# A hybrid attention and recurrent layer on eight cores: one gate group a step later, key rows copied ahead of two convolutions, softmax in interleaved blocks

### Which function is being tuned?

```python
h = rmsnorm(x, norm_g)
q, k, v, f_logit, z_attn, x_lru, z_lru = split(h @ w_in)      # 8 heads of 128; LRU width 1024
c = cumsum(log_sigmoid(f_logit + b_f))                        # per head
s = q @ k.T * 128**-0.5 + c[t] - c[s]; causal; p = softmax(s)
attn = rmsnorm(p @ v) * silu(z_attn)
u = causal_depthwise_conv4(x_lru) + conv_b
r, i = sigmoid(u @ w_r + b_r), sigmoid(u @ w_i + b_i)         # 8 blocks of 128 channels
a = exp(-8 * r * softplus(-lam))
h_t = a_t * h_(t-1) + sqrt(1 - a_t**2) * i_t * u_t            # scan over the tokens
lru = rmsnorm(h) * silu(z_lru)
out = rmsnorm(x + concat(attn, lru) @ w_out, final_norm_g)
```

### What was edited?

Three places are changed. The gates of tile 3 go from behind the own steps of x step 3 to behind x step 4, ahead of that step's own steps, and the turning of `zq` follows those own steps; ScalarE's copy of the turned q comes one unit later in its order. ScalarE begins the convolution of tile 6 behind its copy of key rows 0 and that of tile 7 behind its copy of key rows 1, where before both began behind copy 0. VectorE's part of the softmax goes block by block with two blocks interleaved, each step of a block waiting on a semaphore of that block, where before each step was done for all four blocks; block 0, which is added up from two halves, is read last of the four and no longer first.

```diff
@@ @@
+        block_read = [sem(f"block_read_{j}") for j in range(TT)]
+        block_shifted = [sem(f"block_shifted_{j}") for j in range(TT)]
+        block_capped = [sem(f"block_capped_{j}") for j in range(TT)]
@@ -509,20 +512,20 @@
                                               fold_f[:], start=True, stop=True)
                     mm.then_inc(f_turned, 1)
                 if s == 4:
+                    gate(3, 0, 6)
+                    gate(3, 1, 7)
+                for kind, i in OWN_B[s]:
+                    own_step(kind, i, 4 if kind == "Q" else 5)
+                if s == 4:
                     pe.wait_ge(q_copied, 1)
                     pe.wait_ge(gate_read, 2 * GROUP)
                     turn(zq, 7, q_turned)
-                for kind, i in OWN_B[s]:
-                    own_step(kind, i, 4 if kind == "Q" else 5)
                 if s == 1:
                     pe.wait_ge(sp_neg, 1)
                     gate(0, 0, 6)
                     gate(0, 1, 7)
-                if s == 3:
-                    gate(3, 0, 6)
-                    gate(3, 1, 7)
                 if s == 5:
                     pe.wait_ge(q_ready, 1)
@@ -710,7 +713,8 @@
             for i in range(PROBS_AFTER):
                 if i == NH:
-                    pe.wait_ge(scores_read, 1)
+                    for j in range(TT):
+                        pe.wait_ge(block_read[j], 1)
                 out_step("OL", i)
             turn_probs()
             for i in range(PROBS_AFTER, OL_EARLY):
@@ -897,7 +901,7 @@
                     copy_rows(("Q", 15), 4, q_copied, rstd_q)
                 if (kind, i) == ("gA", 0):
                     u_hi(0)
-                if (kind, i) == ("ZL", 7):
+                if (kind, i) == ("ZL", 8):
                     act.wait_ge(q_turned, 1)
                     activate(by_rows(q_all[:]), turned(7), ACT.Copy).then_inc(q_ready, 1)
                 if (kind, i) == ("Q", 15):
@@ -936,9 +940,8 @@
                     qk_hi_part(i)
                     if i == 2 or i == 4:
                         u_hi(GROUP + i - 1)
-                if (kind, i) == ("KT", 0):
-                    begin_u(6)
-                    begin_u(7)
+                if (kind, i) in (("KT", 0), ("KT", 1)):
+                    begin_u(6 + i)
                 if (kind, i) == ("ZA", 0):
                     u_hi(GROUP)
@@ -1305,6 +1308,35 @@
             def row(j):
                 return probs[:, TRI[j]:TRI[j] + (j + 1) * P]
+            def read_scores(j):
+                b, at = score_at[j]
+                n = (j + 1) * P
+                if j == 0:
+                    nc.vector.tensor_copy(row(0), bank[:, b, at:at + P]).then_inc(first_read, 1)
+                    dve.wait_ge(first_read, 1)
+                    step(nc.vector.tensor_tensor(row(0), bank[:, b, at + P:at + 2 * P], row(0), ALU.add))
+                nc.vector.tensor_tensor(row(j), row(0) if j == 0 else bank[:, b, at:at + n], rstd_x[:, 0:n], ALU.mult
+                                        ).then_inc(block_read[j], 1)
+            def shift_scores(j):
+                dve.wait_ge(block_read[j], 1)
+                nc.vector.scalar_tensor_tensor(out=row(j), in0=row(j), scalar=neg_cq[:, j:j + 1],
+                                               in1=bias[:, 0:(j + 1) * P], op0=ALU.subtract, op1=ALU.add
+                                               ).then_inc(block_shifted[j], 1)
+            def cap_scores(j):
+                dve.wait_ge(block_shifted[j], 1)
+                last = row(j)[:, j * P:(j + 1) * P]
+                nc.vector.tensor_tensor(last, last, cap[:], ALU.min).then_inc(block_capped[j], 1)
+            def max_scores(j):
+                dve.wait_ge(block_capped[j], 1)
+                nc.vector.tensor_reduce(neg_max[:, j:j + 1], row(j), AX_X, ALU.max, negate=True).then_inc(maxed, 1)
             def qk_lo_part(k):
                 dve.wait_ge(qk_hi_ready, k + 1)
@@ -1420,30 +1452,23 @@
                     group_rstd(L_summed, L_var, L_std, 3, rstd_L)
                 if (kind, i) == ("ZA", 15):
                     dve.wait_ge(scores_done, 1)
-                    b, at = score_at[0]
-                    nc.vector.tensor_copy(row(0), bank[:, b, at:at + P]).then_inc(first_read, 1)
-                    for j in (3, 2, 1):
-                        b, at = score_at[j]
-                        n = (j + 1) * P
-                        nc.vector.tensor_tensor(row(j), bank[:, b, at:at + n], rstd_x[:, 0:n], ALU.mult)
-                    dve.wait_ge(first_read, 1)
-                    b, at = score_at[0]
-                    step(nc.vector.tensor_tensor(row(0), bank[:, b, at + P:at + 2 * P], row(0), ALU.add))
-                    nc.vector.tensor_tensor(row(0), row(0), rstd_x[:, 0:P], ALU.mult).then_inc(scores_read, 1)
-                    dve.wait_ge(scores_read, 1)
-                    for j in (3, 2, 1, 0):
-                        ins = nc.vector.scalar_tensor_tensor(
-                            out=row(j), in0=row(j), scalar=neg_cq[:, j:j + 1], in1=bias[:, 0:(j + 1) * P],
-                            op0=ALU.subtract, op1=ALU.add)
-                    step(ins)
-                    for j in (3, 2, 1, 0):
-                        last = row(j)[:, j * P:(j + 1) * P]
-                        ins = nc.vector.tensor_tensor(last, last, cap[:], ALU.min)
-                    step(ins)
-                    for j in (3, 2, 1, 0):
-                        nc.vector.tensor_reduce(neg_max[:, j:j + 1], row(j), AX_X, ALU.max, negate=True
-                                                ).then_inc(maxed, 1)
+                    read_scores(3)
+                    read_scores(2)
+                    shift_scores(3)
+                    read_scores(1)
+                    cap_scores(3)
+                    shift_scores(2)
+                    max_scores(3)
+                    cap_scores(2)
+                    read_scores(0)
+                    shift_scores(1)
+                    max_scores(2)
+                    cap_scores(1)
+                    shift_scores(0)
+                    max_scores(1)
+                    cap_scores(0)
+                    max_scores(0)
                 if (kind, i) == ("OL", 1):
                     dve.wait_ge(exp_done, TT)
                     step(nc.vector.reciprocal(row_inv[:], row_sum[:]))
```

### Where does the old version spend its time?

One profiled execution on the slowest core, in us unless ns is written; L12 is line 12 of the kernel. 1 busy time (PEld: TensorE's weight loads), 2 busy tenths in 40 slices (PEclk: granted clock), 3 DMA queues, 4 the chain that ended last, 5 costly groups with the idle time before them and its releaser, 6 DMA issues.

```text
span 312.5 us, 4330 instructions; the slowest of 8 cores (309.7 to 312.5 us)
## 1 busy us (share of the span) xinstructions
PE 292.5 (94%) x1684; PEld 198.4 (64%) x1684; DVE 147.1 (47%) x201; ACT 139.6 (45%) x224; POOL 97.0 (31%) x77
## 2 busy tenths in 40 slices
PE   0699999999999989999999999999899999999991
PEld 0586666654676657666466877777734998998331
DVE  0667533337951911598688304458387332120202
ACT  2846642325207337911664476653436643443002
POOL 5267344400362526697016323186000000000010
PEclk9999999999999999999999999999999999999998
DMA  5999757988298365666799997879799999999932
GB/s 100 341 309 311 299 202 269 296 249 264 69 268 232 93 221 195 201 201 201 214 295 321 352 275 217 273 272 265 209 299 276 357 331 306 300 339 337 340 149 67
DMA packets 23540, 79.04 MB, mean 253 GB/s; under 512 B 2784, under 2 KB 2912, under 8 KB 23520
## 3 DMA queue, kind: packets, MB, share of 16 engines
q1 hardware_dynamic: 22768, 77.34, 77.8%
q10 hardware_dynamic: 752, 1.43, 1.8%
HBM read 78.24 MB, written 0.52 MB: 252 GB/s over the span
## 4 chain that ended last, share of the span: by engine, by line
PE 87%; DVE 6%; DMA 3%; ACT 2%; issue 1%; SPq 0%; ACTq 0%; DVEq 0%
PE bank L417 16%; PE bank L418 14%; PE bank L419 14%; PE bank L449 13%; PE bank L703 6%; PE bank L692 5%; PE bank L559 4%; DMA raw_ring<-in_XA 3%; PE bank L571 3%; PE bank L603 2%; PE bank L605 2%; PE bank L606 2%; PE bank L493 1%; DVE h_own L1287 1%; PE bank L494 1%; DVE u L1281 1%
## 5 line engine op out<-in xcount | busy, mean ns | idle before, releaser
L417 PE MATMUL bank<-xT,w_hl_ring 128*128 128x512 f32 x128 | 52.4, 409 | 10.5 <-DVE w_hl_ring L1182 10.5
L418 PE MATMUL bank<-xT,w_hl_ring 128*128 128x512 f32 x128 | 50.9, 398 | 0.0
L419 PE MATMUL bank<-xT,w_hl_ring 128*128 128x512 f32 x128 | 50.8, 397 | 0.0
L449 PE MATMUL bank<-raw_ring,own_g 128*64 128x512 f32 x164 | 40.1, 601 | 0.0
L417 PEld LDWEIGHTS bank<-xT,w_hl_ring 128*128 128x128 f32 x128 | 24.7, 193 | 23.7 <-DVE w_hl_ring L1182 10.5
L1070 POOL TENSOR_TENSOR u_hl<-u,u_hl 128x512 fp32r<-128x512 f32 x8 | 16.3, 2032 | 63.5 <-ACT u_hl L751 63.5
L1066 POOL TENSOR_TENSOR sq_sum<-sq_sum,sq 128x512 f32<-128x512 f32 x15 | 25.7, 1712 | 29.9 <-ACT sq L751 28.6
L1164 DVE TENSOR_TENSOR w_hl_ring<-raw_ring,w_hl_ring 128x1024 fp32r<-128x1024 f32 x15 | 19.2, 1280 | 27.1 <-ACT w_hl_ring L751 27.1
L419 PEld LDWEIGHTS bank<-xT,w_hl_ring 128*128 128x128 f32 x128 | 24.6, 192 | 5.4
L418 PEld LDWEIGHTS bank<-xT,w_hl_ring 128*128 128x128 f32 x128 | 24.8, 193 | 4.9
L1134 POOL TENSOR_TENSOR y<-y,gain_out 128x512 f32<-128x512 f32 x1 | 1.3, 1272 | 82.4 <-ACT junk L751 82.4
(11 more groups left out here) (206 smaller groups left out, 548.1 us busy)
## 6 DMA issues: line engine op xcount, KB each, us to landing
raw_ring<-in_Q SPq DMA_DIRECT2D x16, 512.0 KB, 6.4
raw_ring<-in_ZL SPq DMA_DIRECT2D x16, 512.0 KB, 6.2
raw_ring<-in_KT SPq DMA_DIRECT2D x11, 512.0 KB, 6.5
raw_ring<-in_ZA SPq DMA_DIRECT2D x9, 512.0 KB, 10.3
raw_ring<-in_XB SPq DMA_DIRECT2D x8, 512.0 KB, 5.7
raw_ring<-in_OL SPq DMA_DIRECT2D x8, 512.0 KB, 6.0
raw_ring<-in_OA SPq DMA_DIRECT2D x8, 512.0 KB, 19.1
raw_ring<-in_x SPq DMA_DIRECT2D x7, 512.0 KB, 9.1
```

The lines of the kernel that those rows point to most:

```text
L417: nc.tensor.matmul(dst, a_hi, b_hi, start=start, stop=False)
L418: nc.tensor.matmul(dst, a_hi, b_lo, start=False, stop=False)
L419: return nc.tensor.matmul(dst, a_lo, b_hi, start=False, stop=stop)
L449: mm = nc.tensor.matmul(bank[rows, b, :], own_g[:, k, :], raw(n)[:, g * S:(g + 1) * S], start=k == 0, stop=k == KC - 1)
```

### What were the times without the change?

| | before |
|---|---|
| time, median of 3 runs | 314.1 us (313.8 to 314.6) |
| profiled execution, its own time | 314.21 us |
| its span, slowest core (cores 309.7 to 312.5) | 312.5 us |
| TensorE matmul busy | 292.5 us (94%) |
| VectorE busy | 147.1 us (47%) |
| ScalarE busy | 139.6 us (45%) |
| GpSimd busy | 97.0 us (31%) |
| TensorE share of the chain that ended last | 87% |
| TensorE's longest waits | 10.5, 0.8, 0.8, 0.8, 0.6, 0.5 us |
| mean DMA rate | 253 GB/s |

### What was predicted before the run?

TensorE, busy 94% of the span, was taken to bound the kernel. Its waits, -0.83 + 2.6 - 0.57 - 0.46 = +0.75 us, gave a forecast of 314.8 us, range 312.2 to 316.2.

### What happened to the run time?

The kernel now needs 0.61% more time.

The changed kernel takes 315.74 us (median of 11 runs, 314.54 to 318.67) beside 314.2 us of the kernel before (median of 11 runs, 313.8 to 314.84). The ratio is 1.0061, with a 95% interval of 1.0045 to 1.0077: slower by 1.4 to 2.4 us (the medians lie 1.54 us apart). Its runs also scatter over 4.1 us, those of before over 1.0 us.

The account below looks back on a forecast made before the run.

Parts of the forecast that it names:

- The moved gates free TensorE from a wait of 0.83 us: At the fourth gate group: moving it removes TensorE's wait for GpSimd's low half of the inputs, 0.83 us.
- ScalarE gets the sigmoids of the moved gates 4.85 us later: In ScalarE's order: sigmoids 4.85 us later, 1.32 us of idling absorbed, square roots and scan for neg_c about 3.4 us later.
- TensorE waits 2.6 us for `neg_c`: At TensorE's use of neg_c: the late scan exceeds 0.8 us of slack, a new wait of some 2.6 us.
- Copying key rows ahead of one convolution start takes away TensorE's wait of 0.57 us for them: At the convolution starts: copying key rows ahead of one start saves most of TensorE's 0.57 us wait for them.
- the softmax in interleaved blocks its 0.46 us for the probabilities: In the softmax: exponentials start about 2 us and finish about 0.5 us sooner, removing TensorE's wait of about 0.46 us.
- The sum of +0.75 us: Whole kernel: -0.83 + 2.6 - 0.57 - 0.46 = +0.75 us, giving 314.8 us, TensorE's remaining work unchanged.
- The way to the other side: At neg_c: queues have more slack, the scan comes in time, all three waits vanish, 312.3 us; chance of faster 0.30.

### Why was the prediction right in its direction and short in its size?

The main cause first: the kernel became 1.5 us slower by the medians (1.4 to 2.4 us by the ratio's interval) because moving the gate group made TensorE stand idle for 2.08 us, and behind that idle time the granted clock fell to half on five of eight cores of the profiled execution, which costs such a core 1.6 us. The wait by itself was, to 0.1 us, paid for by the waits that the change removed. With the wait filled by nine throwaway matmuls, so that TensorE used `neg_c` no earlier but was never idle, the clock stayed at full and the kernel took 314.22 us, the time of the kernel before (ratio 1.0001, 0.9992 to 1.001).

Step by step:

- **The moved gates free TensorE from a wait of 0.83 us.** Right. From the third gate group to the turning of the softplus values TensorE needs 21.14 us before (112.41 to 133.55) and 20.22 us after (111.28 to 131.50), 0.92 us less.
- **ScalarE gets the sigmoids of the moved gates 4.85 us later, absorbs 1.32 us of idle time, and the scan for `neg_c` comes 3.4 us later.** The mechanism is right, the size a little high. Counted from the third gate group, the sigmoids come 4.6 us later, the square roots 3.2 us, the end of the scan 2.7 us. The idle 1.32 us were absorbed as said; VectorE won another 0.4 us, since its split of the last weights took 1.23 us instead of 1.66.
- **TensorE waits 2.6 us for `neg_c`.** It waited 2.08 us on every core. The term was 0.5 us too large, by the lateness that VectorE made good.
- **Copying key rows ahead of one convolution start takes away TensorE's wait of 0.57 us for them, and the softmax in interleaved blocks its 0.46 us for the probabilities.** Right. With these two parts alone the kernel took 313.18 us, 0.9 us less than before (0.6 to 1.4), where the two waits add up to 1.03. The exponentials began 2.4 us sooner and ended 0.9 us sooner within the softmax (forecast 2 and 0.5); only what TensorE had waited for could be won.
- **The sum of +0.75 us.** This is the step that failed in size: it priced the new wait at its own length alone. By the waits, the sum is 2.08 - 0.92 - 0.57 - 0.46 = +0.13 us, and the cores whose clock stayed up bear that out: from the turning of the softplus values to the last group of matmuls core 1 needs 304.19 - 130.38 = 173.81 us against 172.86 before (306.41 - 133.55), 0.95 us more, which is what was won ahead of that point. The missing term is the clock: 1.62 us on a core that has the drop. The time of the kernel is that of its slowest core: four cores begin their matmuls some 2 us later than the others, three of these four had the drop, and they took 313.1 to 313.6 us, the fourth 311.9. The wait sized 0.5 us too high hid a third of the missing term. So it is in part luck, two errors of opposite sign, that the forecast of 314.8 us fell short of 315.74 by only 0.9 us.
- **The way to the other side,** that the scan still comes in time and the kernel takes 312.3 us, did not happen, but it was the right reading of what was at stake: with VectorE's scan for `neg_c` ahead of its two recurrences the wait vanishes and the kernel took 312.26 us. Not all of that is explained: it is 1.8 us less than before (1.3 to 2.3), and TensorE's waits in that trace account for about 1.2 of them, as a new wait of 0.76 us shows behind the late recurrences.

How well the terms add up shows in the time from the turning of the softplus values to the last group of matmuls, core by core in the profiled executions (what is won ahead of it, 0.9 us with the gates moved, is not in it):

| kernel | cores without the drop | cores with it |
|---|---|---|
| before | 172.8 to 172.9 us (8 cores) | none |
| changed | 173.8 to 173.9 us (3) | 175.4 to 175.5 us (4), 176.0 us (1) |
| changed, the wait filled with matmuls | 174.0 us (8) | none |
| changed, the scan for `neg_c` first | 172.6 us (8) | none |
| convolution starts and softmax alone | 171.7 to 171.8 us (8) | none |
| moved gates alone | 175.0 to 175.1 us (5) | 176.6 to 176.7 us (3) |

The two ends on the slowest core, before and changed:

```profile
133.55 0.60 PE L531 MATMUL bank<-ident,softp 128*8 128x128 f32 x4
...
306.41 0.38 PE L743 MATMUL bank<-ms_y,pair 128*128 128x2 f32 x2 [0.22 <-ACT junk L751]
```

```profile
131.50 0.60 PE L534 MATMUL bank<-ident,softp 128*8 128x128 f32 x4
...
307.48 0.38 PE L747 MATMUL bank<-ms_y,pair 128*128 128x2 f32 x2 [0.22 <-ACT junk L755]
```

The slowest core of the changed kernel is the one with 176.0 us; 0.5 us of that went around a wait of 0.3 us for a transfer of weights. Its span is nevertheless only 1.1 us above the one before, since fewer of its first matmuls ran at half rate (7 instead of 12), which is worth about 1 us at the start.

With the gate move alone on the kernel before, the kernel was slower by a ratio of 1.008 (1.005 to 1.011), with the same wait of 2.1 us and the clock at 0.50 behind it on three of eight cores. So the loss belongs to this one part: 1.25 us of it are the new wait less the old one, and 1.6 us, on a core that has the drop, are the clock. In the whole change the other two parts pay for the first of these, and the clock is what remains.

The Trainium skill, in "TensorE: Matmul & The Clock Gate", section "Part 1: The HAM clock gate", states that the gate has two levels, full and half rate, and that half rate is the state it falls back to when TensorE isn't busy. The traces agree: the stretches have 1.00 or 0.50, or a mean of the two where the switch lies inside. The same section says that the switch to full rate at the start of a kernel comes at a point that varies from run to run. Here the cores of one execution differ in it too: 7 to 13 of the first matmuls of the changed kernel run at half rate. They differ likewise behind the wait: all eight waited 2.1 us, and five of them, or three with the gate move alone, dropped.

### What carries over to other kernels?

A wait of 2 us on TensorE, otherwise always busy, can cost more than its length, here 1.6 us more on the cores hit: look at the granted clock of the stretches behind it, core by core, and count the drop into the sum, since the slowest core sets the time. When work is pushed back on one engine, follow it through every engine's fixed order to the next thing TensorE needs; here gates 4.6 us later on TensorE went through ScalarE's and VectorE's orders and came back to TensorE as a scan 2.7 us late, where the slack was less than 1 us. A small result that TensorE needs soon (a scan of 1.2 us) shouldn't queue behind long work that it does not depend on.

### What did the hardware show unexpectedly?

- After 2.08 us without a matmul, ahead of which TensorE had been busy from 40 us on, the clock fell to 1.2 GHz on some cores, and not at once: on core 4 it fell about 2 us after TensorE had begun to work again (141.52, half rate from 143.7) and rose again at 147.0. On the five cores it fell 2.1 to 2.7 us after the matmul that had waited.
- Waits of 0.46 to 0.83 us in the middle of these kernels had no such drop behind them on any core.
- The scatter of the time goes with it: 314.54 to 318.67 us with the wait, 313.87 to 314.64 us with the same stretch filled. One drop of 1.6 us does not reach the longest of these times; no trace was kept of them, and what else they hold stays open.
- Which cores have the drop goes with their start: in the changed kernel 7 to 11 of the first matmuls run at half rate on the cores with the drop and 10 to 13 on those without, with the gate move alone 7 or 8 and 10 to 13. Why, no run shows.
- The column of the granted clock doesn't show every stretch at half rate. At the start of all these kernels it reads 1.00, but the first matmuls take as long as those behind the wait, 7 of them on the slowest core of the changed kernel and 7 to 13 on the eight cores, before they come 0.23 us apart:

```profile
11.40 0.63 PE L422 MATMUL bank<-xT,w_hl_ring 128*128 128x512 f32 x1
...
14.13 0.40 PE L420 MATMUL bank<-xT,w_hl_ring 128*128 128x512 f32 x1
```

The distance from one matmul to the next of the same form (here 0.43 against 0.23 us) is the surer sign.
